# Products of lower scores and values moved into the PSUM sum of each block's product with the state

### What does this kernel compute?

```python
def step(S, inp):
    r_t, w_t, k_t, v_t, kk_t, a_t = inp
    sa = jnp.einsum('bhij,bhj->bhi', S, -kk_t)
    S = (S * w_t[:, :, None, :] + sa[..., None] * (kk_t * a_t)[:, :, None, :]
         + v_t[..., None] * k_t[:, :, None, :])
    return S, jnp.einsum('bhij,bhj->bhi', S, r_t)
```

### Which lines change?

The eight products of lower scores (`lq[:, e, t, 1, :]`) and values (`vtk`) of a pair were made in one batch into `R[1]`, copied by ScalarE to `lv`, and added by VectorE to each block's product with the state. Now the two products of a block are written to `R[2]` just before that block's product with the state, which adds onto them in PSUM; VectorE copies the sum. The buffer `lv` and two semaphores are gone.

```diff
@@ ScalarE
-                    act.wait_ge(lv_done, p + 1)
-                    copy(lv[:], by_block(R[1][:])).then_inc(lv_read, 1)
                     fill("base")
@@ VectorE
                     for t in range(NB):
                         dve.wait_ge(m1_done, p * NB + t + 1)
-                        if t == 0:
-                            dve.wait_ge(lv_read, p + 1)
-                        V.tensor_tensor(rhs[:, t, :], lv[:, t, :], R[2][:, 0:P], ADD
-                                        ).then_inc(rhs_ready, 1)
+                        V.tensor_copy(rhs[:, t, :], R[2][:, 0:P]).then_inc(rhs_ready, 1)
@@ TensorE
                         done.then_inc(ln_done, 1)
-                    for t in range(NB):
-                        for e in range(2):
-                            done = PE.matmul(R[1][:, t * P + e * HD:t * P + e * HD + HD],
-                                             lq[:, e, t, 1, :], vtk[:, t, heads[e]],
-                                             start=True, stop=True)
-                    done.then_inc(lv_done, 1)
-
 
                     pe.wait_ge(spread_ready, p + 1)
                     PE.matmul(R[5][:], same_block[:], rbuf[:], start=True, stop=True
@@ TensorE
                     pe.wait_ge(join_read, p + 1)
                     for t in range(NB):
+                        for e in range(2):
+                            PE.matmul(R[2][:, heads[e]], lq[:, e, t, 1, :], vtk[:, t, heads[e]],
+                                      start=(e == 0), stop=False, skip_group_check=True)
                         pe.wait_ge(s_ready, p * NB + t + 1)
-                        PE.matmul(R[2][:, 0:P], zq[:, t, 0, :], S[:], start=True, stop=True
-                                  ).then_inc(m1_done, 1)
+                        PE.matmul(R[2][:, 0:P], zq[:, t, 0, :], S[:], start=False, stop=True,
+                                  skip_group_check=True).then_inc(m1_done, 1)
```

More of the change, by code:

```diff
@@ L209, in build_layer @@
     btok, ktok, vtk = (rw(n, [NB, P]) for n in ("btok", "ktok", "vtk"))
-    lv, rhs, utok = (rw(n, [NB, P]) for n in ("lv", "rhs", "utok"))
+    rhs, utok = (rw(n, [NB, P]) for n in ("rhs", "utok"))
     S, SA = rw("S", [P]), rw("SA", [P])
@@ L286, in build_layer @@
         l_read = sem("l_read")
-        ln_done, ln_read, lv_done, lv_read = (
-            sem("ln_done"), sem("ln_read"), sem("lv_done"), sem("lv_read"))
+        ln_done, ln_read = (
+            sem("ln_done"), sem("ln_read"))
         x_done, x_read, w1_done, w1_read = (
```

### What did one profiled run look like?

How to read it: one execution, slowest core, us unless ns; L and a number is a source line. 1 busy time by engine, 2 the same in 40 slices (tenths; PEclk the granted TensorE clock), 3 DMA queues, 4 the chain that set the end, 5 groups by cost and what they waited for, 6 DMA issues and landing times.

```text
span 2917.6 us, 38158 instructions
## 1 busy us (share of the span) xinstructions
PE 2871.7 (98%) x14821; PEld 2326.6 (80%) x14821; DVE 930.3 (32%) x1494; ACT 927.8 (32%) x1182; POOL 1269.2 (44%) x1028
## 2 busy tenths in 40 slices
PE   8999999999999999999999999999999999999998
PEld 7767777777777777888888888888888888888887
DVE  5666446446356354323321110111101111011122
ACT  5443333333333333222233311333123331122222
POOL 2333323333333335455545445444454544454454
PEclk9999999999999999999999999999999999999999
DMA  5212212212212214334442222222232222322223
GB/s 180 73 73 100 91 71 84 92 70 83 94 69 83 93 68 174 141 133 151 147 148 102 99 89 98 101 101 96 81 111 101 90 93 89 113 91 101 92 89 107
DMA packets 65627, 296.13 MB, mean 101 GB/s; under 512 B 6784, under 2 KB 12160, under 8 KB 41344
## 3 DMA queue, kind: packets, MB, share of 16 engines
q1 hardware_dynamic: 57568, 280.17, 27.2%
q10 hardware_dynamic: 7968, 14.68, 1.3%
HBM read 274.12 MB, written 20.71 MB: 101 GB/s over the span
## 4 chain that ended last, share of the span: by engine, by line
PE 92%; DVE 3%; ACT 2%; issue 1%; DVEq 1%; POOL 1%; DMA 0%; ACTq 0%; SPq 0%; POOLq 0%
PE dense L1350 27%; PE dense L1352 27%; PE dense L1351 27%; PE work L1516 1%; PE work L1351 1%; PE work L1350 1%; PE work L1352 1%; DVEq L853 1%; PE work L1568 1%; ACT whi L555 0%; PE work L1613 0%; PE work L1548 0%; PE work L1531 0%; DVE probs L955 0%; DVE Y L1156 0%
## 5 line engine op out<-in xcount | busy, mean ns | idle before, releaser
L509 POOL TENSOR_TENSOR wlo<-raw,whi 128x512 fp32r<-128x512 f32 (+1 forms) x1008 | 1255.3, 1275 | 1629.5 <-ACT whi L555 1629.5
L1350 PE MATMUL dense<-H_hi,whi 128*128 128x512 f32 x2672 | 1075.7, 403 | 16.2 <-DVE H_lo L881 9.6
L1352 PE MATMUL dense<-H_hi,wlo 128*128 128x512 f32 x2672 | 1043.7, 391 | 0.0
L1351 PE MATMUL dense<-H_lo,whi 128*128 128x512 f32 x2672 | 1043.2, 390 | 0.0
L555 ACT ACTIVATE whi<-raw 128x2048 fp32r<-128x2048 f32 (+2 forms) x261 | 455.6, 1747 | 1535.0 <-PE dense L1352 1447.5
L1350 PEld LDWEIGHTS dense<-H_hi,whi 128*128 128x128 f32 x2672 | 502.8, 188 | 147.3 <-issue 34.8
L1352 PEld LDWEIGHTS dense<-H_hi,wlo 128*128 128x128 f32 x2672 | 502.6, 188 | 107.4
L1351 PEld LDWEIGHTS dense<-H_lo,whi 128*128 128x128 f32 x2672 | 503.2, 188 | 101.7 <-issue 5.8
L1352 PE MATMUL dense<-G_hi,wlo 128*128 128x512 f32 x693 | 269.6, 389 | 0.0
L1350 PE MATMUL dense<-G_hi,whi 128*128 128x512 f32 x693 | 269.6, 389 | 0.0
L1351 PE MATMUL dense<-G_lo,whi 128*128 128x512 f32 x693 | 269.6, 389 | 0.0
(11 more groups left out here) (267 smaller groups left out, 2260.2 us busy)
## 6 DMA issues: line engine op xcount, KB each, us to landing
raw<-w_slots SPq DMA_DIRECT2D x101, 1024.0 KB, 4.9
raw<-w_gu SPq DMA_DIRECT2D x88, 1024.0 KB, 4.7
raw<-w_down SPq DMA_DIRECT2D x64, 704.0 KB, 4.0
gates_dram<-gout ACTq DMA_DIRECT2D x32, 256.0 KB, 2.1
gin<-gates_dram SPq DMA_DIRECT2D x16, 512.0 KB, 3.8
X<-xT SPq DMA_DIRECT2D x8, 512.0 KB, 9.6
xin<-xT SPq DMA_DIRECT2D x16, 256.0 KB, 3.5
x_dram<-x ACTq DMA_DIRECT2D x16, 256.0 KB, 3.7
```

Of the source, the lines that this page charges most:

```text
L509: done = nc.gpsimd.tensor_tensor(wlo[s][:, at], raw[s][:, at], whi[s][:, at].bitcast(f32), SUB)
L1350: PE.matmul(bank[:], whi[s][:, wk], hi[:, k, :], start=(k == first), stop=False)
L1351: PE.matmul(bank[:], whi[s][:, wk], lo[:, k, :], start=False, stop=False)
L1352: done = PE.matmul(bank[:], wlo[s][:, wk], hi[:, k, :], start=False, stop=(k == last))
```

### How long did it take before?

| | |
|---|---|
| time, median of 3 | 2918.82 us |
| time of the profiled execution | 2919.44 us |
| its span in the trace | 2917.6 us |
| TensorE matmul busy | 2871.7 us (98%) |
| TensorE weight load busy (overlaps) | 2326.6 us (80%) |
| VectorE busy | 930.3 us (32%) |
| ScalarE busy | 927.8 us (32%) |
| GpSimd busy | 1269.2 us (44%) |
| TensorE in the chain that ended last | 92% |
| granted TensorE clock | 0.997 |

### What did the forecast say?

TensorE sets the time, its instructions covering 98% of the span. Moved passes add 12 to 14 us over eight pairs, less a microsecond for smaller later waits: 2931 us, range 2926 to 2935; slower by over 0.2%: 0.84.

### Did it help?

The edit cost 0.51% of the run time.

The changed kernel takes 2934.74 us (median of five runs, 2932.19 to 2939.67) against 2918.82 us (five runs, 2918.15 to 2920.58). The ratio is 1.0051, with a 95% interval of 1.004 to 1.0061: 15.9 us slower. The profiled execution was the longest of the five (2939.67 us, span 2937.9 us), so its trace holds about 5 us more than the median.

What follows compares the result with a forecast made beforehand.

Steps and rivals of the forecast that it cites:

- The products at the old place cost nothing that could be saved: Between transposes and spread: products fill TensorE's wait for VectorE; without them it idles 1.6 to 1.7 us per pair.
- The route by which the change would have ended at no loss: Six middle pairs: VectorE may have the spread early, products only change places, about 2920 us; within 0.2%: 0.13.
- The products at the new place: Ahead of the state products, no hole to fill: 1.5 to 1.7 us per pair, 12 to 14 us in eight.
- Give-backs: Smaller waits later, after the moved products: a microsecond given back.
- What was taken off ScalarE and VectorE: ScalarE's batch copy and VectorE's addition of 0.28 us a block, which becomes a copy: not on the path.

### Why was the prediction right?

The forecast was 2931 us (2926 to 2935), slower; measured were 2934.74 us against 2918.82 us.

**The main cause.** The eight products of a pair stood between the transposes and the spread's matmul. The spread is VectorE's write of `rbuf`, which that matmul reads, and TensorE has to wait for it anyway. The change took the products out and left the wait empty: TensorE sat idle there for 12.2 us in the profile after, in eight waits of about 1.5 us, where the kernel before had 0.1 us. At the new place, ahead of the products with the state, TensorE had no idle time before or after the change, so the moved passes lengthen the path: each of the seven pairs from the first spread to the last grew by 1.67 us, 13.4 us for eight. With the products left out altogether the kernel took 2919.08 us, the same as the 2919.39 us of the kernel before in the same series of runs, which makes them: at the old place they were free, and what they cost is their price at the new one.

**The products at the old place cost nothing that could be saved: right.** With the products made a second time at the old place the changed kernel took 2932.9 us, no more than without, and the idle time there was 0.0 us. The prediction drew this from the first and the last pair, where the spread ended within 0.1 us of the products. It set the wait at 1.6 to 1.7 us a pair; 1.5 us were measured. The route by which the change would have ended at no loss, a spread that is ready early in the six pairs between, did not hold: the wait came in all eight.

**The products at the new place: the mechanism right, the size a little low.** The prediction took 0.37 to 0.43 us a block, from four like passes between dense work and from a quarter of the old batch, 12 to 14 us in all. Measured in one block, from the first short pass to the next dense product, were 0.80 us in the changed kernel and 0.37 us with the products left out: 0.43 us, 13.8 us in 32 blocks, at the top of those bounds. The whole times agree: 2932.9 us with the products made twice, 2919.08 us with none, 13.8 us apart. No row of before could show 0.05 us a block of it: the product with the state holds off the next one for 0.27 us where it took 0.22.

**Give-backs: about half of what was set down.** The prediction took a microsecond off for smaller waits later. One wait shrank: TensorE's for VectorE in the triangular inverse, in eight waits, was 4.1 us in all before and 3.6 us after. Behind the last pair nothing came back: the two longest waits of TensorE there are 4.4 and 2.2 us in both kernels. The half microsecond is about what lies between the 13.8 us of moved passes and the 13.4 us by which the eight pairs grew.

**What was taken off ScalarE and VectorE: worth little, as forecast.** Eight copies of 0.597 us went from ScalarE, whose busy time fell by 4.6 us. VectorE's step per block takes 290 ns on average as a copy and took 286 ns as an addition. Dense products of TensorE stand between that step and the product that reads it, and TensorE waited for it in no block.

**What remains goes with the granted clock, and the prediction had no term for it.** 15.9 us less 13.4 us leaves 2.5 us. The run of the changed kernel at a mean granted clock of 0.997, that of the kernel before in its profile, took 2932.19 us, which is 13.4 us more than the median before; the other four runs had 0.996 or 0.995 and took 2.5 to 7.5 us longer. With the products made twice all four runs had 0.997, and their median lies 13.5 us above that of the kernel before. The profiled execution, 5 us over the median, shows where such time lies. Its span is 20.3 us longer; 2.6 us of that are there before the first spread, 11.7 us come in seven pairs, and 6.0 us after the last spread, of which some 1.7 are the last pair's moved passes. In the profile with the products made twice, which has the same passes at the new place, these three are -1.2, 11.8 and 1.7 us: the pairs agree to 0.1 us, and the rest does not belong to every execution. Whether the change makes a lower clock more frequent is open: the clock fell in the first pair in the profile of the changed kernel and of each of its three variants, and not in the one profile of the kernel before. That 2934.74 us still lies within the range, by 0.26 us, is luck; by the moved passes alone the time would have been 2932 us.

**Busy time would not have told.** The changed kernel shows 2878.2 us of busy matmul in a span of 2937.9 us; the one with the products made twice shows 2886.5 us in 2929.9 us: busier and no slower. The Trainium skill, "Trainium Kernel Development and Optimization", section Performance Expectations, calls matmul busy time a bad metric for how close a kernel is to roofline, because matmuls are pipelined. These two traces agree in so far as the busy time does not follow the span; how close either is to roofline no run here shows.

### What carries over to other kernels?

A batch of products that looks like overhead (made early, copied out, added later) may be standing in a wait, and then costs its engine nothing; before it is moved, look at when the next thing that this engine waits for is ready, to the tenth of a microsecond. Summing in PSUM took a copy off ScalarE (and off VectorE nothing), but on this kernel, bound by TensorE, what counted was that engine's idle time and passes on the path. Where such a wait is laid open, moving other ready work there wins most of it back: two dense steps a pair, taken from a place with slack, brought the changed kernel to 2924.89 us, 5.5 us above the kernel before in the same series, where the change without them cost 13.5 us.

### What did the runs show of the hardware?

A copy of 128x128 float32 from PSUM took VectorE as long (290 ns on average, 32 copies) as the addition of the same size with a second operand from SBUF (286 ns), so leaving the operand out bought nothing. The addition in the kernel before:

```profile
L1174 DVE TENSOR_TENSOR rhs<-lv,work 128x128 f32<-128x128 f32 x32 | 9.2, 286 | 24.5 <-PE work L1605 24.5
```

TensorE's granted clock fell after some waits and not after others. In the first pair, the kernel after and then the kernel before (each time the timeline of TensorE, then a stretch of 4 us: busy us of PE, PEld, DVE, ACT and POOL with counts, granted clock, DMA share, GB/s):

```profile
270.97 2.07 PE L1488 MATMUL work<-tmp,cst 128*128 128x512 f32 x2 [3.03 <-DVE icl L1083]
```

```profile
270.00:274.00 4.00, 3.03 (x8) 1.89 (x9) 3.82 (x4) 0.07 (x1) 3.71 (x3) 0.51 0.00 0
```

```profile
269.62 1.12 PE L1493 MATMUL work<-tmp,cst 128*128 128x512 f32 x2 [1.63 <-DVE icl L1085]
272.97 0.38 PE L1500 MATMUL work<-cst,vbuf 128*128 128x128 f32 x1 [1.35 <-DVE vbuf L925]
```

```profile
270.00:274.00 4.00, 2.65 (x19) 1.97 (x18) 3.43 (x4) 1.08 (x2) 4.00 (x3) 1.00 0.00 0
```

After a wait of 3.03 us the clock stood at half, 1.2 instead of 2.4 GHz, and two passes of 128x512 took 2.07 us. In the kernel before, after a wait of 1.63 us, the same two took 1.12 us, and the clock stayed full after the next wait of 1.35 us too. The eight new waits of about 1.5 us brought no fall either: from 300 to 1095 us the granted clock was 1.00 in both kernels.

The length of the wait does not settle it. Behind the recurrence TensorE waits for GpSimd, for 2.17 or 2.18 us in all five profiles (the kernel before, the changed one, and the changed one without the products, with them made twice, and with dense work moved into the wait). In four of them it went on at the full clock; in the one of the kernel after it went on at half. That one, and then the kernel before:

```profile
1154.19 0.79 PE L1345 MATMUL dense<-H_hi,whi 128*128 128x512 f32 x1 [2.18 <-POOL wlo L509]
```

```profile
1152.00:1156.00 4.00, 1.82 (x5) 1.49 (x5) 2.46 (x2) 1.94 (x2) 2.05 (x2) 0.77 0.67 224
```

```profile
1137.39 0.49 PE L1350 MATMUL dense<-H_hi,whi 128*128 128x512 f32 x1 [2.18 <-POOL wlo L509]
```

```profile
1136.00:1140.00 4.00, 2.61 (x11) 2.17 (x12) 1.90 (x2) 2.43 (x2) 1.98 (x3) 1.00 0.63 201
```

The first eight passes behind this wait took 3.49 us at the lower clock and 1.95 us in the kernel before, which is 1.5 us of the 6.0 us that the profiled execution lost after the last spread. The Trainium skill, "TensorE: Matmul & The Clock Gate", section What's actually happening, names two states, half rate and full rate, and activity as what decides between them. The rows agree on the two levels, the 0.77 being a stretch that holds both; why the same wait ended so differently they do not show.
